# Gated scan: a log-space scan with GpSimd differences, replaced by block decays grown in place and packed by ScalarE

### What does this kernel compute?

```python
def chunked_gated_scan(q, k, v, log_g):
    ...
    bcum = jnp.cumsum(lg.astype(jnp.float32), axis=3)
    ...
    attn = jnp.einsum('bhntk,bhnsk,bhntsk->bhnts', q, k, decay.astype(q.dtype))
    o_intra = jnp.einsum('bhnts,bhnsv->bhntv', attn, v)
    ...
    u = jnp.einsum('bhnsk,bhnsv->bhnkv', k * jnp.exp(b_last - bcum).astype(k.dtype), v)
    ...
    o_inter = jnp.einsum('bhntk,bhnkv->bhntv', q * jnp.exp(bcum).astype(q.dtype), s_prev)

def bidir_scan(q, k_f, k_b, v, lg_f, lg_b):
    flip = lambda t: jnp.flip(t, axis=2)
    o_f = chunked_gated_scan(q, k_f, v, lg_f)
    o_b = flip(chunked_gated_scan(flip(q), flip(k_b), flip(v), flip(lg_b)))
    return o_f + o_b
```

### Which lines change?

The logarithms, sums and differences go. Gates stay as decays between 0 and 1: `decay[0]` holds one per token, `decay[l]` one per block of 2^l tokens, made from pairs of `decay[l-1]` by one multiply (`more`); the last such product is gt. The keys `kts` and the queries `qd` are multiplied in place at each level: in half of the blocks by the total decay of the neighbouring block (`totals` reads one value `half` times). Ahead of each level's multiply ScalarE copies the half that scores need into `mks` and `mqs`. After the last level `kts` is the key decayed to the tile's end and `qd` the query decayed from its start, so the separate arrays kd, b, lg, d and f2 go, and GpSimd has no part in the scan. Transposed keys and the updates use PSUM banks 0 and 1, which the 32-wide scores use too. `nats` has three buffers. The order table is new: PERIOD is 22, gates of tile n + 1 are made about while tile n's levels end, and the far scores come ahead of the 32-wide ones. In `Modulate` the due times follow.

```diff
--- before.py
+++ after.py
-    SPACES = 4
-    PERIOD = 28
+    PERIOD = 22
+    LEAD, LEVEL = 17, 1.22
...
+        self.decay = [t(f"decay{l}", [P, 2, 3, P >> l]) for l in range(LEVELS)]
...
-            yield (n - 2) * self.PERIOD + 56 if n >= 2 else 0
-            nat, loaded = self.nats[:, n % 2], self.nat[n % 2]
+            yield self.LEAD + (n - 3) * self.PERIOD + 27.5 if n >= 3 else 0
+            nat, loaded = self.nats[:, n % 3], self.nat[n % 3]
             rows = self.p1[n * P:(n + 1) * P]
-            if n >= 2:
-                SP.wait_ge(*self.attended(n - 2))
+            if n >= 3:
+                SP.wait_ge(*self.attended(n - 3))
...
-        yield from by_time(*(paced(program(n), n * self.PERIOD, 1) for n in range(NT) for program in (attend, prepare)))
-
...
+        yield from by_time(*(paced(program(n), self.LEAD + n * self.PERIOD, 1) for n in range(NT) for program in (attend, prepare)))
+
+    def at_level(self, l):
+
+        return self.LEVEL * (l - 1)
...
+        yield -17
+        PE.wait_ge(*self.nat[n % 3](3 * (n // 3) + 2))
         if n:
-            PE.wait_ge(*self.fed(n - 1))
+            PE.wait_ge(*self.qk_copied(n - 1))
+            PE.wait_ge(*self.signs(n - 1))
+            if self.modulate is not None:
+                PE.wait_ge(*self.modulate.added(2 * n - 1))
...
-        yield 18.5
-        PE.wait_ge(*self.faded(n))
-        if self.modulate is not None:
-            PE.wait_ge(*self.modulate.added(2 * n + 1))
+        yield 8.8
+        PE.wait_ge(*self.keys_grown(LEVELS * n + LEVELS - 1))
+        if n:
+            PE.wait_ge(*self.o_copied(n - 1))
         for r in range(2):
             for j in range(3):
-                last = PE.transpose(ps[:, 6 + r, j * P:j * P + P], self.kd[:, r, j, :], ident[:])
+                last = PE.transpose(ps[:, r, j * P:j * P + P], self.kts[:, r, j, :], ident[:])
         last.then_inc(*self.keys.inc())
-        yield 21
+        yield 11
         PE.wait_ge(*self.kn_copied(n))
         for r in range(2):
             for j, (col, w, at) in enumerate(self.VCOL):
-                last = PE.matmul(ps[:, 6 + r, at:at + w], self.kn[:, r, j * P:(j + 1) * P], nat[:, col:col + w], start=True, stop=True)
+                last = PE.matmul(ps[:, r, at:at + w], self.kn[:, r, j * P:(j + 1) * P], nat[:, col:col + w], start=True, stop=True)
         last.then_inc(*self.updated.inc())
...
-        yield 24
-        PE.wait_ge(*self.mixed(8 * n + 3))
+        yield self.at_level(4) + 0.4
+        PE.wait_ge(*self.diagonal(n))
+        PE.wait_ge(*self.keys_packed(LEVELS * n + 2))
+        PE.wait_ge(*self.queries_packed(LEVELS * n + 2))
         if n:
             PE.wait_ge(*self.made64(n - 1))
         for l in range(4):
             last = scores64(l, l, False)
         last.then_inc(*self.scored.inc())
-        yield self.PERIOD + 5.5
-        PE.wait_ge(*self.mixed(8 * n + 7))
-        if n:
-            PE.wait_ge(*self.o_copied(n - 1))
+        yield 11.3
+        PE.wait_ge(*self.placed(3 * n))
+        PE.wait_ge(*self.keys_packed(LEVELS * n + LEVELS - 1))
+        PE.wait_ge(*self.queries_packed(LEVELS * n + LEVELS - 1))
+        for l in range(4, 8):
+            last = scores64(l, l - 4, l == 7)
+        last.then_inc(*self.scored.inc())
+        yield 14.5
+        PE.wait_ge(*self.keys_packed(LEVELS * n + LEVELS - 1))
+        PE.wait_ge(*self.queries_packed(LEVELS * n + LEVELS - 1))
+        PE.wait_ge(*self.fed(n))
...
-        yield 6.2
+        V.scalar_tensor_tensor(out=lt[:], in0=lt[:], scalar=0.0, in1=two(f1[:]), op0=ALU.min, op1=ALU.subtract).then_inc(*self.log_sig.inc())
+        yield -7.8
         V.wait_ge(*self.sig_f(n))
         for j in range(2):
-            m = vo.mark(V.tensor_scalar(self.by_channels(f1[:], j), self.by_channels(sg[:, 0], j), self.oml[:, j:j + 1], self.lb[:, j:j + 1], ALU.mult, ALU.add))
+            m = vo.mark(V.tensor_scalar(decay[0][:, :, 1 + j, :], self.by_channels(sg[:, 0], j), self.oml[:, j:j + 1], self.lb[:, j:j + 1], ALU.mult, ALU.add))
+        V.wait_ge(*self.sig_k(n))
+        if n:
+            V.wait_ge(*self.keys(n - 1))
+        for j in range(2):
+            keyed = V.tensor_scalar(kt[:, :, 1 + j, :], self.by_channels(sg[:, 1], j), self.oml[:, j:j + 1], None, ALU.mult)
+        keyed.then_inc(*self.keyed.inc())
         V.wait_ge(*m)
...
-        for j in range(3):
-            V.tensor_tensor_scan(out=b[:, 0, j, :], data0=self.one[:], data1=lg[:, 0, j, :], initial=0.0, op0=ALU.mult, op1=ALU.add)
-            last = V.tensor_tensor_scan(out=b[:, 1, j, ::-1], data0=self.one[:], data1=lg[:, 1, j, ::-1], initial=0.0, op0=ALU.mult, op1=ALU.add)
-        last.then_inc(*self.summed.inc())
-        yield 12.2
+        floored = vo.mark(V.tensor_scalar(decay[0][:, :, 1:3, :], decay[0][:, :, 1:3, :], 1e-30, None, ALU.max))
+        yield -5.6
+        V.wait_ge(*self.keyed(n))
         V.wait_ge(*self.qk_copied(n))
         if n:
-            V.wait_ge(*self.scored(3 * (n - 1) + 1))
...
+            V.wait_ge(*self.scored(3 * (n - 1) + 2))
+        V.tensor_tensor(mk[:, 0], kt[:, 0], kt[:, 1], ALU.add).then_inc(*self.diagonal.inc())
+        V.wait_ge(*floored)
+        V.wait_ge(*self.decay_a(n))
+        V.tensor_tensor(queries, bc(qt.unsqueeze(1), [P, 2, 3, P]), decay[0][:], ALU.mult).then_inc(*self.begun.inc())
         for l in range(1, LEVELS + 1):
-            yield 16.8 + 1.6 * l
-            V.wait_ge(*self.grown(LEVELS * n + l - 1))
-            if n and l == 4:
-                V.wait_ge(*self.scored(3 * (n - 1) + 2))
-            V.tensor_tensor(self.sides(mk[:, l], l, 0, 1 << l - 1, 1), self.sides(self.space(n, l)[:, 0], l, 0, 1 << l - 1, 1),
-                            self.sides(kt[:, 0], l, 0, 3 * P + (1 << l - 1), 1), ALU.mult)
-            V.tensor_tensor(mq[:, l - 1], self.space(n, l)[:, 1], qt, ALU.mult).then_inc(*self.mixed.inc())
...
+            yield self.at_level(l) + 0.6
+            half, blocks = 1 << l - 1, P >> l - 1
+            total = decay[l - 1][:].rearrange("p r j b -> p (r j b)")
+            more = decay[l][:].rearrange("p r j b -> p (r j b)") if l < LEVELS else self.gt[:, n].rearrange("p r j -> p (r j)")
+            if l > 1:
+                V.wait_ge(*m)
+            else:
+                V.wait_ge(*self.begun(n))
+            if n:
+                V.wait_ge(*self.queries_grown(LEVELS * (n - 1) + min(l, LEVELS - 1)))
+            m = vo.mark(V.tensor_tensor(more, total[:, 0::2], total[:, 1::2], ALU.mult))
+            V.wait_ge(*self.keys_packed(LEVELS * n + l - 1))
+            keys = self.sides(kt[:, 0], l, 0, 3 * P + half, 1)
+            V.tensor_tensor(keys, keys, self.totals(total, l, 1, 3 * blocks - 1), ALU.mult).then_inc(*self.keys_grown.inc())
+            V.wait_ge(*self.queries_packed(LEVELS * n + l - 1))
+            later = self.sides(queries[:, 0], l, 3 * P, half - 3 * P, 1)
+            V.tensor_tensor(later, later, self.totals(total, l, 3 * blocks + 1, -3 * blocks - 1), ALU.mult).then_inc(*self.queries_grown.inc())
+        yield 13
+        V.wait_ge(*self.updated(n))
+        V.tensor_tensor(self.u[:, n, 0], ps[:, 0, :], self.heads[:], ALU.mult)
+        V.tensor_tensor(self.u[:, n, 1], ps[:, 1, :], self.heads[:], ALU.mult).then_inc(*self.fed.inc())
+
+    @staticmethod
+    def totals(x, l, first, side):
+
+        half = 1 << l - 1
+        return bass.AP(tensor=x.tensor, offset=x.offset + first, ap=[x.ap[0], [2, 3 * P // (2 * half)], [side, 2], [0, half]])
...
-        yield 7.7
...
+        S.wait_ge(*self.keyed(n))
+        S.wait_ge(*self.qk_copied(n))
         for l in range(1, LEVELS + 1):
...
-            yield 13.5 + 2.15 * l
-            S.wait_ge(*self.spaced(LEVELS * n + l - 1))
-            d = self.space(n, l)
-            S.activation(d, d, ACT.Exp).then_inc(*self.grown.inc())
+            half = 1 << l - 1
+            yield self.at_level(l)
+            if l > 1:
+                S.wait_ge(*self.keys_grown(LEVELS * n + l - 2))
+            if n and l == 1:
+                S.wait_ge(*self.scored(3 * (n - 1) + 2))
+            S.activation(self.sides(self.mks[:, l], l, 0, half, 1), self.sides(kt[:, 0], l, 0, 3 * P + half, 1), ACT.Copy).then_inc(*self.keys_packed.inc())
+            S.wait_ge(*(self.queries_grown(LEVELS * n + l - 2) if l > 1 else self.begun(n)))
+            S.activation(self.sides(self.mqs[:, l - 1], l, 0, half, 1), self.sides(queries[:, 0], l, 3 * P, half - 3 * P, 1), ACT.Copy).then_inc(*self.queries_packed.inc())
+        yield 10.1
+        S.wait_ge(*self.keys(n))
+        S.activation(self.kn[:], ps[:, 0:2, 0:384], ACT.Copy).then_inc(*self.kn_copied.inc())
...
-    def pool(self):
...
-                G.tensor_tensor(sides(d[:, 0], l, 0, h, 1), sides(b, l, h - 1, 3 * P + 1, 0), sides(b, l, 0, 3 * P + h, 1), ALU.subtract)
-                G.tensor_tensor(sides(d[:, 1], l, 0, h, 1), sides(b, l, 3 * P, h - 3 * P, 1), sides(b, l, 3 * P + h, -3 * P - 1, 0),
```

(3 more changed lines are left out.)

174 lines of the change are left out of this document (58 added, 116 removed).

### Where does the old version spend its time?

How to read it: one execution, slowest core, us unless ns; L and a number is a source line. 1 busy time by engine, 2 the same in 40 slices (tenths; PEclk the granted TensorE clock), 3 DMA queues, 4 the chain that set the end, 5 groups by cost and what they waited for, 6 DMA issues and landing times. The chain is left out here.

```text
span 3802.8 us, 83247 instructions
## 1 busy us (share of the span) xinstructions
PE 3134.4 (82%) x36396; PEld 2654.8 (70%) x36396; DVE 2142.7 (56%) x3567; ACT 1341.1 (35%) x2390; POOL 578.6 (15%) x466
## 2 busy tenths in 40 slices
PE   7999986666899999645468998779999688886699
PEld 7988884444798888534357897777778577775344
DVE  3455447877625555479776365466676344553452
ACT  3133325644421333356443232234444122221541
POOL 0200004431002000145310011001000122221100
PEclk9999996767999999856589999899999699998899
DMA  3532213214435221131243344463331421112330
GB/s 126 173 98 79 79 39 97 79 48 164 151 101 184 80 79 47 55 74 48 81 163 127 138 153 146 160 187 112 110 103 61 116 48 40 45 40 70 144 108 34
DMA packets 268263, 378.79 MB, mean 100 GB/s; under 512 B 45173, under 2 KB 207277, under 8 KB 266552
## 3 DMA queue, kind: packets, MB, share of 16 engines
q1 hardware_dynamic: 165834, 260.49, 22.2%
q10 hardware_dynamic: 102066, 112.97, 8.6%
HBM read 256.42 MB, written 118.94 MB: 99 GB/s over the span
## 5 line engine op out<-in xcount | busy, mean ns | idle before, releaser
L385 PE MATMUL psum<-proj_w_low,h_high 128*128 128x344 f32 (+1 forms) x1984 | 668.9, 337 | 17.5 <-DVE proj_y L411 14.4
L385 PE MATMUL psum<-proj_w_high,h_high 128*128 128x344 f32 (+1 forms) x1984 | 658.0, 332 | 0.0
L385 PE MATMUL psum<-proj_w_high,h_low 128*128 128x344 f32 (+1 forms) x1984 | 657.1, 331 | 0.0
L385 PEld LDWEIGHTS psum<-proj_w_low,h_high 128*128 128x128 f32 x1984 | 376.8, 190 | 33.4 <-DVE proj_y L411 16.2
L385 PEld LDWEIGHTS psum<-proj_w_high,h_high 128*128 128x128 f32 x1984 | 376.7, 190 | 6.9
L385 PEld LDWEIGHTS psum<-proj_w_high,h_low 128*128 128x128 f32 x1984 | 376.3, 190 | 7.1
L385 PE MATMUL psum<-proj_rest_w_low,h_high 128*128 128x304 f32 x640 | 207.7, 325 | 34.2 <-DVE proj_rest_w_low L400 22.6
L869 POOL TENSOR_TENSOR scan_d<-scan_b 128x384 f32<-128x384 f32 x112 | 124.2, 1109 | 622.5 <-DVE scan_b L710 608.6
L411 DVE COPY proj_y<-psum 128x344 f32<-128x344 f32 (+1 forms) x130 | 70.3, 541 | 243.7 <-PE psum L385 235.2
L1169 DVE COPY diff_wt<-psum 128x512 f32<-128x512 f32 x64 | 44.3, 692 | 282.6 <-PE psum L1115 282.6
L385 PE MATMUL psum<-proj_rest_w_high,h_low 128*128 128x304 f32 x640 | 194.6, 304 | 0.0
(11 more groups left out here) (416 smaller groups left out, 6954.7 us busy)
## 6 DMA issues: line engine op xcount, KB each, us to landing
proj_raw<-in_w_in SPq DMA_DIRECT2D x24, 1376.0 KB, 6.6
proj<-proj_y ACTq DMA_DIRECT2D x192, 172.0 KB, 1.8
delta_x<-dn_qkv SPq DMA_DIRECT2D x40, 384.0 KB, 5.2
proj<-proj_y ACTq DMA_DIRECT2D x68, 224.0 KB, 1.9
dn_prep_x<-proj SPq DMA_DIRECT2D x54, 256.0 KB
proj_raw<-in_w_in SPq DMA_DIRECT2D x7, 1792.0 KB, 9.3
modulate_w<-in_mod_w SPq DMA_DIRECT2D x16, 768.0 KB, 4.6
merge_z<-proj SPq DMA_DIRECT2D x8, 1536.0 KB, 7.2
```

Source lines behind the costliest of these rows:

```text
L385: last = PE.matmul(self.ps[:, j % self.banks, 0:self.width], hp[:, kt, tokens], wp[:, c % 2, kt, :], start=kt == 0 and n == 0, stop=kt == ...
```

### How fast was the old version?

| | |
|---|---|
| median of 3 runs | 3813.74 us (3802.19 to 3826.7) |
| profiled execution, own time | 3804.65 us |
| its span | 3802.8 us |
| busy over the span | PE 3134.4, DVE 2142.7, ACT 1341.1, POOL 578.6 us |
| mean granted TensorE clock | 0.897 |
| scan stage, layer 0 | first DMA issued at 568.93, last copy of o at 850.02 us |
| scan stage, layer 1 | first DMA issued at 1581.78, last copy of o at 1869.38 us |

### What did the forecast say?

VectorE was nearest to full, with a load wait; after the change a ring of waits, 30 and 27.5 us a tile, would bound it. Gains of 14.6 and 44.5 us, together 59, from 3813.74 gave 3755, range 3690 to 3822.

### Faster or slower?

New time over old: 0.9917, so faster.

The changed kernel takes 3779.45 us in the median of four runs (3770.01 to 3787.14), the kernel before 3811.55 in the same comparison (3802.19 to 3826.7). The ratio is 0.9917, with a 95% interval of 0.9892 to 0.9942: some 32 us faster, 0.8%. The forecast was 3755 in a range of 3690 to 3822, so the gain is about half of the 59 us forecast, and within the 1% that the prediction called no change.

A forecast was written before the change was run, and what follows sets the result against it.

The forecast's parts named there:

- the ring: Chain of waits through the engines from one tile's first key pack to the next's: 30 us layer 0, 27.5 layer 1.
- 3 q and k transposes: TensorE: low-rank products 1.22, VectorE's bias adds 0.6, then q and k transposes 1.12, ending at 12.6 us.
- 5 start of 32-wide scores: TensorE's scores wait for VectorE's u products, in layer 0 also far scores and a modulation piece: 18.6 and 16.0 us.
- steps 7 and 8: After the scores, VectorE's mk0, qd and placings take 4.6 us, then ScalarE's am32 packing and first key pack 0.6 + 1.26.
- Step 4: State updates on TensorE, taken as 2.0 us at full clock, ending at 14.6 us in both layers.
- The rival of a low clock: TensorE's clock stays low: tiles 35.2 and 29.9 us, kernel 3814; chance 0.20, shared with a ring as long as before.
- the burst: GpSimd's eight mask adds of 2.2 us run together near 1663 in layer 1, costing 4 us (bounds 2 and 10).
- Step 1: Seven levels of ScalarE pack and VectorE multiply at 1.12 us, plus a copy of o: 8.1 us.
- The rival of a dear level loop: Skipping copies and in-place multiplies run slower, 0.6 us more per level eating the whole gain; from 3790 up, chance 0.12.
- Step 6: The 32-wide scores on TensorE take 4.9 us (3.3 to 5.6), ending at 23.5 us in layer 0, 20.9 in layer 1.
- tail: Work after the last tile's first pack, through attention products and the copy of o: 28 us in each layer.
- The reading of the load wait: TensorE waits 4.28, 4.06 and once 17.86 us because two buffers delay the tile's load; a third buffer removes this.

The follow-up runs named there:

- run 1: Changed kernel with the far placing moved ahead of VectorE's wait for the 32-wide scores; ratio 0.9897 to the kernel before.
- run 5: Changed kernel with layer 0's first modulation piece moved behind the 32-wide scores on TensorE; ratio 0.9912 to the kernel before.
- run 12: Changed kernel with far placing earlier, am32 and first modulation piece later, mask adds spread, q and k transposes behind the updates; 3722.99 us, 0.9779 to the kernel before.
- run 2: Changed kernel with far placing ahead of the score wait and am32 packing behind the next tile's first packs; ratio 0.9838 to the kernel before.
- run 8: Changed kernel with unread transposes filling TensorE's longest rest and the two short rests before key and q/k transposes; ratio 0.9891 to the kernel before.
- run 6: Kernel before with the third load buffer alone, nothing else of the change; ratio 0.9913 to the kernel before.
- run 7: Changed kernel with 64 unread transposes in TensorE's load wait at the head of layer 0, shifting later code; 3781.44 us in one run.
- run 3: Changed kernel with unread transposes in TensorE's longest rest, before the attention products; ratio 0.9928 to the kernel before.
- run 4: Changed kernel with GpSimd's mask adds spread over tiles 4 to 7 and their stores behind all tile loads; ratio 0.9938 to the kernel before.

### Why was the prediction half right?

The steps of the ring against the rows, in us from the first key pack, for a tile of layer 0 without a gap in its scores (630.51), one with (660.38) and one of layer 1 (1721.98):

| end of step | forecast L0 | 630.51 | 660.38 | forecast L1 | 1721.98 |
|---|---|---|---|---|---|
| 1 levels | 8.1 | 9.0 | 9.0 | 8.1 | 9.0 |
| 3 q and k transposes | 12.6 | 13.6 | 12.9 | 12.6 | 12.9 |
| 4 updates | 14.6 | 17.0 | 16.4 | 14.6 | 16.4 |
| 5 start of 32-wide scores | 18.6 | 20.7 | 20.7 | 16.0 | 18.0 |
| 6 their end | 23.5 | 23.1 | 27.1 | 20.9 | 22.3 |
| 8 next first pack | 30.0 | 29.9 | 33.8 | 27.4 | 29.05 |

- **The mechanism held.** The waits before u and before mk0, the queue behind them and the load that no longer waits (but for 2.48 us once in layer 1) are as forecast. Runs 1, 5 and 12 moved layer 0 by about what each step was priced at, and runs 1 and 2 layer 1 by that or more. In the tile of layer 1 steps 7 and 8 took 4.8 and 2.0 us where 4.6 and 1.9 were forecast.
- **Step 4 failed by size.** The updates took 2.84 to 3.78 us in all sixteen tiles, not 2.0. The step argued that the clock, once risen behind TensorE's resumption, would be up for them. In the tile at 1721.98 it was up at 1731.0 (granted 1.00), but fell again in the short waits ahead of the updates (0.50 from 1734.7). In this tile that also made the far scores 1.76, which then ended after u. Updates and far scores together are 0.8 to 2 us a ring over the forecast; run 8, with its three fills, is shorter by 15.3 us in layer 1 and 8.0 in layer 0. The prediction held against the low clock that TensorE's rests would be shorter, and the rest ahead of the attention products is 6.76 us in this tile. The rival of a low clock gave 29.9 us for a tile of layer 1, and 29.0 to 29.9 came (without the ring of the burst and the two before it, 31.2 and 31.4); its 35.2 for layer 0 was too long, since the first piece of each tile there still ran at 2.76.
- **Step 1 was 0.9 short.** Packs take 0.52 us and in-place multiplies 0.55 from level 3 on, but 0.70 and 0.87 at level 1, where single tokens alternate. The rival of a dear level loop fell. The prediction's reading that level 1 multiplied at 0.54 before was wrong, though: the shortest of its key multiplies (L727) took 0.64.
- **Step 6 hit the mean, not the cases.** The 32-wide scores took 4.4 us in the mean of layer 0's seven rings and 5.1 in layer 1's, where 4.9 was forecast; but 2.4 without a gap and up to 6.6 with one, where 3.3 and 5.6 were the bounds. Where a gap falls into the scores a tile of layer 0 takes 33 to 34 us, elsewhere 28.8 to 29.9 (the first ring, of 39.1, waits for the pieces). Rows of one such tile, and of one without:

```profile
681.31 1.58 PE L608 MATMUL psum<-scan_mqs,scan_mks 32*32 32x32 f32 x160
...
686.60 0.90 PE L608 MATMUL psum<-scan_mqs,scan_mks 32*32 32x32 f32 x48 [3.71 <-issue]
```

```profile
651.47 2.17 PE L608 MATMUL psum<-scan_mqs,scan_mks 32*32 32x32 f32 x208
```

- **The sum.** Layer 0: first pack some 1 us early (the second stands at 598.61, less 1.6 for a first level), seven rings 1.8 longer than forecast, tail 1.9 longer: 13.5 us lost. Layer 1: first pack 1.7 early, counted from the stage's first row, seven rings 2.6 longer, 2.7 more for the ring with the burst (36.8, which is 6.7 over the mean of the others, against the 4 forecast), tail 2.1 longer: 21.2 lost. 59.1 less 34.7 is 24.4, which the stages show (1.3 and 23.2).
- **What was luck.** The median, 3779, lies in the band of 3730 to 3785 that the prediction gave to its own forecast. The condition of that band, both rings within 1.5 us, does not hold: they are 1.8 and 2.6 us longer, and layer 1's, with 29.0 to 31.4 us but for the burst, are nearer to the rival of a low clock. The two profiled executions differ by 17.5 us only, where 59 were forecast.
- **The reading of the load wait failed in two ways.** The prediction put the long wait of 17.86 us down to the buffer. In the trace of before, too, SyncE issues 64 small DMAs of `Bias` for 52.84 us, and the load stands behind them (rows below); the third buffer only covers it. The bias read back just ahead of the load (1920 KB) is the other half: in the changed kernel the three loads issued behind it take 12.0 to 13.8 us to land, elsewhere 2.3 to 7.3. And the prediction never priced the buffer alone. It set 32 us against 22 and took the difference for what the rewrite could give; the comparison should have been with a VectorE of 28 us without the load wait, which is run 6 and loses nothing against the change (0.9913 and 0.9917). SyncE's queue before:

```profile
1596.47 52.84 SPq L1588 DMA_DIRECT2D rpb_skewed<-rpb_rows  x64
1650.91 0.49 SPq L1591 DMA_DIRECT2D na_bias_t<-rpb_skewed  x1
1651.44 0.59 SPq L541 DMA_DIRECT2D scan_nats<-proj  x1
```

- **The gap.** The Trainium skill ("Runtime: NRT & Kernel Launch", Instruction fetch mechanics) has code arrive in blocks of 256 instructions. Run 7 agrees: 128 matmuls with 128 weight loads. That a crossing is mostly hidden, as the same section of the Trainium skill has it, does not hold in this burst, where some 100 matmuls pass in 1 us: the gaps are up to 4.57 us (run 3), and 8.28 once (run 6).

What stays open: why the stages outside the scan took 3252 to 3271 us in these executions (most of it in the `delta` products), and with that why the medians of runs 4 and 5 don't show what their scan stages gained. Moving the 64 small DMAs to another queue, or the read of the bias behind the tile's load, was not tried.

### What carries over to other kernels?

When a change joins a prefetch with a rewrite, price each alone: here one more buffer was worth the whole gain, and the rewrite turned a full VectorE into a ring of waits that was longer in layer 0 and shorter in layer 1. Here taking work off the fullest engine paid only after the in-order queues were sorted so that less that was ready stood behind a wait; two moved steps (run 2) gave as much again as the whole change. Look on the DMA-issuing engine's queue, too, for what stands ahead of a late load.

### What did the runs show of the hardware?

- TensorE's clock fell in short waits just ahead of the step that needs it: granted 1.00 from 1731.0 to 1732.6, 0.55 in the next 2.1 us, in which it worked 0.89, and 0.50 in the updates, which took 3.62 us. Filling the rest of 6.76 us elsewhere did not help (3.0 to 3.8 in seven of eight tiles of layer 1); filling the short ones as well did (1.92 in 12 of 16 tiles).
- In bursts of short matmuls (32x32 and 64x64) TensorE stops at places of the program that lie 128 matmuls apart, not at each: 0.9 to 2.7 us in layer 0 of run 5, 3.15 to 4.0 in layer 0 of the changed kernel when loads of 0.54 MB and more move at that time, and 8.28 in run 6 beside 1.66 MB.
- 64 DMA issues of 30 KB each held SyncE's queue for 52.84 to 56.06 us, 0.83 to 0.88 us each. A tile's loads issued behind a load of 1920 KB landed after 12.0 to 13.8 us, elsewhere after 2.3 to 7.3.
